# A hybrid attention/retention decoder step: five value buffers, squares inside the last output run, and more constant matmuls in attention steps 9 to 17

## The edit

- Value units 11 to 15 go to new buffers: unit 11 to `kp` (key pages, once all products are done), unit 13 to `QB[:, 2:6]`, units 12, 14 and 15 to slots 2, 0 and 1, with waits to match. The value jobs and gathers sit at other steps; the eighth value job is now inside step 31 and only one gather stands behind the loop.
- SyncE's order: all key pages come before value units 3 and 4; units 11 and 13 before output weights 9 and 10; units 12, 14 and 15 after them.
- Steps 9 to 17 run five constant matmuls and not three.
- `squares(3)` runs tile by tile inside the last output run of layer 1, with the wait on the stored states moved ahead of it.

```diff
--- before.py
+++ after.py
@@ -92,14 +92,28 @@
 EXP_AT = {15: 0, 25: 1}
 DN_AT = {16: 0, 26: 1}
 
-V_AT = {17: 0, 19: 1, 21: 2, 23: 3, 27: 4, 29: 5, 31: 6}
-GATHER_AT = {18: 0, 20: 1, 22: 2, 24: 3, 28: 4, 30: 5}
-V_LOAD_AT = {9: ((2, (0, 1)),), 10: ((2, (2, 3)),), 18: ((3, (3,)), (4, (3,))), 20: ((5, (3,)), (6, (3,))),
-             22: ((7, (3,)), (8, (3,))), 24: ((9, (3,)), (10, (3,))), 28: ((11, (3,)), (12, (3,))),
-             30: ((13, (3,)), (14, (3,)))}
+V_AT = {17: 0, 20: 1, 22: 2, 24: 3, 27: 4, 28: 5, 30: 6, 31: 7}
+GATHER_AT = {19: 0, 21: 1, 23: 2, 25: 3, 28: 4, 30: 5, 31: 6}
+V_LOAD_AT = {9: ((2, (0, 1)),), 10: ((2, (2, 3)),), 18: ((3, (3,)), (4, (3,))), 21: ((5, (3,)), (6, (3,))),
+             23: ((7, (3,)), (8, (3,))), 25: ((9, (3,)), (10, (3,)), (11, (3,)), (13, (3,))),
+             28: ((12, (3,)), (14, (3,))), 29: ((15, (3,)),)}
+LATE_SLOT = {11: 3, 12: 2, 13: 4, 14: 0, 15: 1}
+
+
+def value_slot(u):
+
+    return LATE_SLOT.get(u, u % 3)
+
+
+def value_loads(u):
+
+    return sum(value_slot(i) == value_slot(u) for i in range(u + 1))
+
+
 
 PER_STEP = 3
-STEP_PRODUCTS = 3
+STEP_PRODUCTS = (3, 5)
+FULLER_FROM = 9
 IDLE_PRODUCTS = (0, 0, 0, 3, 0)
 
 
@@ -238,7 +252,7 @@
                 jobs += [(("og", GATHER_AT[x]), "D")]
             if x in V_AT:
                 jobs += [(("ov", V_AT[x]), "A")]
-    jobs += [(("og", NB - 2), "D"), (("ov", NB - 1), "A"), (("og", NB - 1), "D")]
+    jobs += [(("og", NB - 1), "D")]
     for g in range(ADA_EVEN, ADA_LATE, 2):
         jobs += norm(1) if g == ADA_EVEN else norm(2) if g == ADA_NORM else []
         jobs += [(("adr", g), "A"), (("adr", g + 1), "A"), (("ada", g), "D"), (("ada", g + 1), "D")]
@@ -557,7 +571,7 @@
         x_loaded, rows_loaded, pages_loaded = sem("x_loaded"), sem("rows_loaded"), sem("pages_loaded")
         raw_loaded = [sem(f"raw_loaded{i}") for i in range(4)]
         k_page = [sem(f"k_page{i}") for i in range(4)]
-        v_unit = [sem(f"v_unit{i}") for i in range(3)]
+        v_unit = [sem(f"v_unit{i}") for i in range(5)]
         early_loaded = [sem(f"early_loaded{i}") for i in range(4)]
         spare_loaded = [sem(f"spare_loaded{i}") for i in range(4)]
         late_loaded = [sem(f"late_loaded{i}") for i in range(4)]
@@ -619,7 +633,8 @@
             return (prod_a, prod_b)[g % 4 // 2][:, g % 2, :]
 
         def value_page(u, j):
-            return vp_c[:, j] if u % 3 == 2 else (vp_a, vp_b)[u % 3][:, j, 1]
+            s = value_slot(u)
+            return (vp_a[:, j, 1], vp_b[:, j, 1], vp_c[:, j], kp[:, j], QB[:, 2 + j])[s]
 
         def value_unit(eng, u, js):
 
@@ -628,12 +643,20 @@
                 eng.wait_ge(lo_ready, N_OUT_EVEN)
             elif u == 2:
                 wait_job(eng, ("cq", 1))
+            elif u in (11, 13):
+                eng.wait_ge(prod_ready, NPG)
+            elif u == 12:
+                eng.wait_ge(v_used, 5)
+            elif u == 14:
+                wait_job(eng, ("ov", 4))
+            elif u == 15:
+                eng.wait_ge(v_used, 6)
             elif u % 2 == 0:
                 wait_job(eng, ("ov", (u - 3) // 2))
             else:
                 eng.wait_ge(v_used, (u - 3) // 2 + 1)
             for j in js:
-                page(eng, 4 * u + j, cache_v, value_page(u, j), v_unit[u % 3])
+                page(eng, 4 * u + j, cache_v, value_page(u, j), v_unit[value_slot(u)])
 
         def wait_job(eng, name):
 
@@ -1093,7 +1116,7 @@
                 bank = open_job(("ov", b))
                 pe.wait_ge(samp_dve, 7 + 5 * (b // 4))
                 for u in (2 * b, 2 * b + 1):
-                    pe.wait_ge(v_unit[u % 3], 64 * (u // 3 + 1))
+                    pe.wait_ge(v_unit[value_slot(u)], 64 * value_loads(u))
                     for j in range(4):
                         mm = pe.matmul(bank[QD * j:QD * j + QD, :], weights_of(b, u % 2 * 4 + j), value_page(u, j),
                                        start=u % 2 == 0, stop=u % 2 == 1)
@@ -1141,7 +1164,7 @@
                     close(mm)
                     scores_at(x + AHEAD)
                     if x + 1 < min(CONV_OUT_AT):
-                        for r in range(STEP_PRODUCTS):
+                        for r in range(STEP_PRODUCTS[x >= FULLER_FROM]):
                             pe.matmul(Gp[r % 2][:, 1, 0:CH], ident, con[:, C_COS:C_COS + CH], start=True, stop=True)
                     if q == TB - 1:
                         head_out(h)
@@ -1175,8 +1198,6 @@
                         past_values(V_AT[x])
                     if x in CONV_OUT_AT:
                         conv_out(CONV_OUT_AT[x])
-            gather(NB - 2)
-            past_values(NB - 1)
             gather(NB - 1)
 
             pe.wait_ge(g_ready, 5)
@@ -1662,8 +1683,6 @@
                         if u == 2:
                             act.wait_ge(pages_loaded, 32)
                         value_unit(act, u, js)
-            value_unit(act, 2 * NB - 1, (3,))
-            past_values(NB - 1)
 
             def gates(layer):
 
@@ -1775,6 +1794,10 @@
                     take_pair(ADA_LATE)
                     for q in range(KD):
                         ahead(out_start(2) + q + 2)
+                        if q == 2:
+                            spare_states_left(act)
+                        if q >= 2:
+                            squares(3, q - 2, q - 1)
                     break
                 for b in range(TB):
                     wait_job(act, ("rvn", h, b))
@@ -1804,8 +1827,7 @@
                 if h == 2:
                     for q in range(KD):
                         ahead(out_start(0) + q + 2)
-            spare_states_left(act)
-            squares(3)
+            squares(3, KD - 2)
             modulate(3)
             gates(1)
             squares(4, KD - 2)
@@ -2669,20 +2690,19 @@
             key_pages(0, 4)
             out_weights(N, N + 4)
             values(0, 2)
-            key_pages(4, 56)
+            key_pages(4, 64)
             values(3, 5)
-            key_pages(56, 64)
             out_weights(N + 4, N + 6)
             values(5, 7)
             out_weights(N + 6, N + 7)
             values(7, 9)
             out_weights(N + 7, N + 9)
-            values(9, 11)
+            values(9, 12)
+            values(13, 14)
             out_weights(N + 9, N + 11)
-            values(11, 13)
-            out_weights(N + 11, N + 12)
-            values(13, 16)
-            out_weights(N + 12, N + 16)
+            values(12, 13)
+            values(14, 16)
+            out_weights(N + 11, N + 16)
 
             def ffn(layer):
                 wg, wu, wd = A["w_ffn_gate"][layer], A["w_ffn_up"][layer], A["w_ffn_down"][layer]
```

## What the kernel has to compute

```python
def _rmsnorm(x, g):
    xf = x.astype(jnp.float32)
    y = xf * lax.rsqrt(jnp.mean(xf * xf, axis=-1, keepdims=True) + EPS)
    return (y * g.astype(jnp.float32)).astype(x.dtype)
...
    kp = cache_k[e, page_table].reshape(Bd, -1, H, hd)
    vp = cache_v[e, page_table].reshape(Bd, -1, H, hd)
...
    s_p = jnp.einsum('bqhd,bkhd->bhqk', q, kp, preferred_element_type=jnp.float32) * scale
    s_p = s_p + cq[..., None] - cum_p.transpose(0, 2, 1)[:, :, None, :]
...
    p = jax.nn.softmax(jnp.concatenate([s_p, s_n], axis=-1), axis=-1)
    o = (jnp.einsum('bhqk,bkhd->bqhd', p[..., :P].astype(v.dtype), vp)
         + jnp.einsum('bhqk,bkhd->bqhd', p[..., P:].astype(v.dtype), v))
...
        x = x + g1 * out
        hf = _rmsnorm(x, W['norm_ffn_g'][l]) * (1.0 + sc2) + sh2
```

## The kernel as it stood

| | before |
|---|---|
| median of 3 runs | 1831.8 us (1825.12 to 1832.57) |
| profiled execution, its own time | 1830.48 us |
| its span in the trace | 1828.7 us |
| TensorE matmul busy | 1738.9 us (95%) |
| VectorE, ScalarE, POOL busy | 852.9, 578.1, 218.7 us |
| granted TensorE clock, mean | 0.965 |
| chain that ended last | PE 89%, DVE 3%, POOL 2%, issue 2% |

### Its profile

How to read it: one execution, slowest core, us unless ns; L and a number is a source line. 1 busy time by engine, 2 the same in 40 slices (tenths; PEclk the granted TensorE clock), 3 DMA queues, 4 the chain that set the end, 5 groups by cost and what they waited for, 6 DMA issues and landing times.

```text
span 1828.7 us, 32415 instructions
## 1 busy us (share of the span) xinstructions
PE 1738.9 (95%) x13140; PEld 1558.0 (85%) x13140; DVE 852.9 (47%) x1534; ACT 578.1 (32%) x847; POOL 218.7 (12%) x231
## 2 busy tenths in 40 slices
PE   4899998889999999999999999999998999999998
PEld 3799765558999999998979878798687999999998
DVE  2489657526323233334517546366474433333334
ACT  2323245224431222223324424334323432222223
POOL 1000188303000000001001201102111000000002
PEclk7799899898999999999999999999999899999999
DMA  7654375756435435422323716236643233333221
GB/s 252 206 167 152 116 208 164 228 174 228 130 91 185 165 92 180 163 78 82 99 81 109 214 53 191 92 109 210 241 150 93 58 92 93 93 91 92 83 77 63
DMA packets 288329, 248.92 MB, mean 136 GB/s; under 512 B 9256, under 2 KB 240072, under 8 KB 288207
## 3 DMA queue, kind: packets, MB, share of 16 engines
q1 hardware_dynamic: 265156, 177.91, 32.2%
q0 software_dynamic: 15824, 58.99, 9.3%
q10 hardware_dynamic: 7235, 10.42, 1.7%
HBM read 224.05 MB, written 23.70 MB: 135 GB/s over the span
## 4 chain that ended last, share of the span: by engine, by line
PE 89%; DVE 3%; POOL 2%; issue 2%; ACT 1%; ACTq 1%; DMA 1%; SPq 0%; DVEq 0%; POOLq 0%
PE product L846 65%; PE product L861 6%; PE job L726 2%; PE job L1365 2%; PE job L1348 2%; PE job L720 1%; PE job L759 1%; PE job L1019 1%; POOL sqa L2492 1%; PE job L1340 1%; PE job L1259 1%; PE job L1031 1%; PE job L804 1%; PE job L1239 1%; PE job L1248 1%
## 5 line engine op out<-in xcount | busy, mean ns | idle before, releaser
L846 PE MATMUL product<-H_hi,w_lo 128*128 128x260 f32 x2368 | 674.7, 285 | 3.0 <-ACT gate L1391 2.9
L846 PE MATMUL product<-H_lo,w_hi 128*128 128x260 f32 x2368 | 669.4, 283 | 0.0
L846 PE MATMUL product<-H_hi,w_hi 128*128 128x260 f32 x2368 | 668.8, 282 | 0.0
L846 PEld LDWEIGHTS product<-H_hi,w_lo 128*128 128x128 f32 x2368 | 446.2, 188 | 16.4 <-issue 16.0
L846 PEld LDWEIGHTS product<-H_hi,w_hi 128*128 128x128 f32 x2368 | 446.9, 189 | 0.0
L846 PEld LDWEIGHTS product<-H_lo,w_hi 128*128 128x128 f32 x2368 | 446.6, 189 | 0.2
L1841 DVE TENSOR_TENSOR w_lo<-raw,w_hi 128x1024 fp32r<-128x1024 f32 (+2 forms) x244 | 279.5, 1146 | 169.5 <-ACT w_hi L1391 168.2
L1391 ACT ACTIVATE w_hi<-raw 128x1024 fp32r<-128x1024 f32 (+2 forms) x244 | 238.1, 982 | 197.4 <-PE product L846 145.1
L846 PE MATMUL product<-G_hi,w_lo 128*128 128x260 f32 x912 | 261.9, 287 | 5.9 <-DVE X L1938 2.5
L846 PE MATMUL product<-G_lo,w_hi 128*128 128x260 f32 x912 | 260.0, 285 | 0.0
L846 PE MATMUL product<-G_hi,w_hi 128*128 128x260 f32 x912 | 259.6, 285 | 0.0
(11 more groups left out here) (355 smaller groups left out, 2177.5 us busy)
## 6 DMA issues: line engine op xcount, KB each, us to landing
spare<-in_ada_w POOLq DMA_DIRECT2D x24, 1024.0 KB, 9.3
raw<-in_w_in_odd SPq DMA_DIRECT2D x48, 512.0 KB, 3.8
raw<-in_w_ffn_gate SPq DMA_DIRECT2D x44, 512.0 KB, 4.1
raw<-in_w_ffn_up SPq DMA_DIRECT2D x44, 512.0 KB, 3.7
kp<-in_cache_k SPq DMA_DIRECT2D x64, 256.0 KB, 2.9
raw<-in_w_ffn_down SPq DMA_DIRECT2D x32, 512.0 KB, 4.1
st<-in_state_ret POOLq DMA_DIRECT2D x28, 512.0 KB, 4.4
out_ret_sample<-st POOLq DMA_DIRECT2D x28, 512.0 KB, 5.0
```

The costliest lines, as they stand in the source:

```text
L846: mm = pe.matmul(Gp[slot][:, c, 0:CH], w[:, j, k, :], x[:, (first + k) % KD, cols], start=k == 0 and p == 0, stop=k == kt - 1 and p == 2)
```

## A guess before measuring

TensorE, busy 95% of the span, was taken to bound both changed places. Norm 9, key order 5 + 3, buffers and value jobs 6, less 6 for constant matmuls: 17 us saved, giving 1815 us, range 1804 to 1825.

## Measured

Faster: a run takes 1.0% less time than it did.

The changed kernel took 1813.78 us (median of 6 runs, 1808.37 to 1816.69) against 1832.07 us for the kernel before on the same chip (1825.12 to 1838.59): 0.9896 of it, 95% interval 0.9871 to 0.9922, or 19 us less (14 to 24). The spans of the two profiled executions are 1810.5 and 1828.7 us.

What follows compares the result with a forecast made beforehand.

Steps and rivals of the forecast that it cites:

- 9 us from the norm: Norm behind the odd output run: squares moved inside the run save 8.1 us of waiting and about 1 us of slow clock.
- 8 us from the attention: Attention: gains of 5 us waiting, 3 us clock and 6 us from buffers and value jobs, less 6 us for constant matmuls.
- 8.1 us of waiting: Odd output run: way from X to TensorE's mean falls from 11.0 us to the even run's 2.9 us.
- 1 us of clock: TensorE's mean, 4.43 us after the long wait against 2.53 us in the even run: shorter wait gives back about 1 us.
- Keys first: Attention: loading all keys first ends POOL's 10.96 us stall, giving TensorE back 5 us of waiting and 3 us of clock.
- the late value units as the danger: Value units 3 and 4 queue behind the last key page; attention could lose 36 us, total 1845 us; slower given 0.03.
- The reason: Late value units are unlikely to hurt, since the second to the fourth value jobs move back a step too.
- Five buffers and one value job less at the end: End of the attention: value-buffer loads in the chain and TensorE's idle time between 381 and 412 us; gain 6 us.
- the two loads in the chain: Last value buffers in the attention: their DMA costs 4.14 and 3.94 us in the chain.
- The eighteen more constant matmuls: Attention, TensorE's stream: eighteen more at 1.37 us per three are 8.2 us, partly hidden in waits; cost 6 us.
- 2 us of the eighteen: Constant matmuls: TensorE is full from 288 to 306 us; about 2 us should hide in waits before and behind.

## Review

### Why the time came out as predicted, and which steps were wrong

The forecast was 1815 us (1804 to 1825); measured were 1813.78 us against 1832.07 us, 0.9896 of the kernel before (0.9871 to 0.9922). The total was right. Its terms were 9 us from the norm and 8 us from the attention (5 + 3 + 6 - 6). The first was right in size and wrong in its split; the second was put together from terms none of which came out as said. That the total came so close is in part luck: the errors of the terms cancelled.

**The main causes of the measured gain are two, at different places of the kernel.** The squares inside the last output run: alone they took the kernel to 0.9950 of before (0.9934 to 0.9966), 9.1 us. And the changes to the attention together, about 10 us: the whole change gives 0.9896, the squares alone 0.9950. The attention's changes without the squares were not run. In no run does one of them give that gain by itself. The key order alone gave 0.9998 (0.9983 to 1.0014). Everything but the key order gave 0.9944 (0.9926 to 0.9962), no more than the squares alone show. Everything but the two more buffers and the new ends of the value jobs gave 0.9966 (0.9946 to 0.9986), no better than the squares alone either. Everything but the extra constant matmuls gave 0.9922 (0.9899 to 0.9944), so the constants may have a share in the 10 us, which the intervals leave open. What is shown is that the key order pays only with the new buffers and value jobs in place, and they only with it.

**The norm: 9 us, right, but not made as said.** The forecast took 8.1 us of waiting (11.0 us from the last update of X to the mean, against 2.9 us in the even run) and 1 us of clock. It counted the first from the end of an update and the second from the start of one; from the same mark the difference is 8.6 us. Nor was the X update at 1402.01 us the last. A block of that run takes 2.92 us (20.43 us for seven), and the chain counts 17.5 us from the run's start at 1384.02 to 1401.51 us, which is six of eight blocks: the run did not end near 1402 us, TensorE worked on it until about 1407 us. Its own wait was the 6.2 us that the list of its waits had for POOL's sum, and 0.5 us after the change, so 5.7 us. The clock gave back more than forecast: the mean fell from 4.43 to 3.07 us and the products behind from 12.16 to 10.96 us, 2.6 us. Together 8.3 us; the whole way from the start of that run to the gates of the next one shrank by 8.2 us. The size of the clock's part changes from trace to trace, its sign does not: from the start of the mean to the end of those products the three kernels with the 6.2 us wait took 25.0 to 25.5 us, the six with the 0.5 us wait 21.1 to 22.8 us, so it is worth 2.2 to 4.3 us. The Trainium skill, "TensorE: Matmul & The Clock Gate", section "Part 1: The HAM clock gate", lists two states of that clock, 1.2 GHz when idle and 2.4 GHz when busy; the trace agrees, with 0.50 granted in the 7 us behind the idle stretch and 1.00 from 1430 us on.

In what follows, the front part of the attention runs from step 8 (the convolution's group squares) to the first block of the convolution's output in step 19, and the tail from there to the output run behind the loop. A value job is TensorE's product of two units of value pages with the softmax weights; there are eight.

**Keys first gives 5 us of waiting and 3 us of clock: wrong as a step of its own.** The forecast read POOL's stall of 10.96 us for key pages as the thing that held the attention, and credited its end to the queue order. With the order alone, that stall was gone and the time the same (0.9998): TensorE stood 3.86 us in step 19 for a value unit now issued behind the last key page, where it had stood 3.94 us for VectorE, and POOL stood 10.4 us for a result of VectorE that in turn came behind TensorE's late block. The stall changed places. With the new buffers and value jobs in place the same edit was worth 8.8 us (0.9944 against 0.9896), as much as the forecast's 8 us: what was wrong is that the order gives it alone. The forecast did name the late value units as the danger, and gave the later value jobs as the reason why they would not hurt. The fear did not come true in the changed kernel, where TensorE waits 3.1 us in all for value pages, at two value jobs. The reason is not borne out: with key order, five constants, squares and three buffers, moving the second to the fourth value job a step back gave 0.9966 against 0.9977, with overlapping intervals, and TensorE's wait of 3.4 us at the second value job became one of 3.1 us at the third. Attention's two parts together took 145.47 us with the later steps and 144.65 us without. The Trainium skill, the same page, section "Architectural detail: the array is 16× 32×32, not 1× 128×128", says that the queue of each GpSimd core is strictly first in, first out. The traces agree: in the kernel before, POOL's next softmax division came behind the key product that waited 11.0 us, and with the new order alone the next key product came behind the division that waited 10.4 us.

**Five buffers and one value job less at the end give 6 us: too small beside the key order, and nothing without it.** With the later steps and the key order but three buffers and the old last jobs, the tail of the attention took 81.04 us, in the changed kernel 71.82 us; by the ratios the difference is 0.9966 against 0.9896, 13 us, with the intervals apart. TensorE's waits for value pages make up 4.5 us of it (7.6 against 3.1 us); the rest is not explained. The forecast took the two loads in the chain, 4.14 and 3.94 us, as the cost. In the kernel before TensorE waited only 0.3 and 3.2 us for them; with the key order, the later steps and three buffers it waited 1.3 and 3.2 us for the same two and 3.1 us for one more. The 13 us and the 8.8 us of the key order are not to be added: each is what is lost when one half of a joint change is taken out, and the whole is worth about 10 us. The forecast added them as if each stood alone. Buffers and the new steps of the last jobs were not taken apart, and neither was run with the second value job left in step 19.

**The eighteen more constant matmuls cost 6 us: too much.** In the kernel before they cost 2.7 us (0 to 5). In the changed kernel, taking them out gave 0.9922 (0.9899 to 0.9944) against 0.9896: no gain at all, and a loss of 5 us by the middle values, which the intervals do not settle. Where TensorE has no idle time each step grows by 0.88 us (1.36 to 2.24 us). The forecast let 2 us of the eighteen hide in waits; about 3 us did: over the attention TensorE waited 8.9 to 10.1 us for ScalarE's softmax weights in the four kernels with three matmuls a step, and 5.5 to 6.5 us in the five with five. And with three matmuls the head output at step 11 took 4.05 us in the kernel before, 3.69 us in the kernel with only the squares moved and 4.04 us in the changed kernel with three; in all five kernels with five matmuls it took 2.35 us. One kernel with three also had 2.35 us, so five of five against one of four suggests that the matmuls make the high clock there more likely; nine traces do not show more.

**Chance.** 3.4 of the 18.2 us between the two profiles come from a stretch that no edit touches, at 0.59 against 0.88 granted clock; it is in neither of the causes above.

### What to carry to other kernels

A stall in a queue that several users share is only gone when nobody is put behind in its place: removing POOL's 11 us wait for key pages gave nothing by itself, nothing that shows with the first users of the delayed pages moved a step back, and 8.8 us only once the last value units also had buffers and steps of their own. A part of such a change cannot be priced alone and added. So for each load that is moved earlier, look up who is issued behind it and when that is needed. And count a serial chain behind a run from the moment when the critical engine stops, as the list of its waits gives it, not from the item that the chain names; then add what the clock loses behind the idle time (here 2.2 to 4.3 us, when a wait of 6.2 us went down to 0.5 us).

### What the runs showed of the hardware that was not expected

- The same instructions ran at very different granted clocks in different executions. From 212 to 226 us, ahead of every edit, eight kernels showed 0.59, 0.88, 0.88, 0.59, 0.64, 1.00, 1.00 and 0.88, and a ninth 0.66. Two traces of the same attention code differed by 4.9 us over it, so a difference of that size between single traces says nothing by itself.
- Constant matmuls that cost 0.88 us a step where TensorE was full cost less than half of their 8 us over nine steps in the kernel as it was (2.7 us, 0 to 5), since about 3 us of them ran in time that TensorE would have waited for ScalarE.
- A wait of 6.2 us for the mean's input cost another 2.2 to 4.3 us behind it, in matmuls at the 1.2 GHz level. Behind a wait of only 0.5 us the clock fell to that level too, for a shorter time (0.50 from 1402 to 1408 us in the changed kernel).
